# The first eight products of a split-precision layer stack: chunk 0 in halves, the input split before chunk 1, squares in wide instructions

### Which function is being tuned?

```python
def rmsnorm(x, g):
    xf = x.astype(jnp.float32)
    y = xf * lax.rsqrt(jnp.mean(xf * xf, axis=-1, keepdims=True) + RMS_EPS)
    return (y * g.astype(jnp.float32)).astype(x.dtype)

def gmlp_shortconv_mixer(h, w_in, w_s, b_s, conv_w, w_out):
    proj = h @ w_in
    a_u, a_v, g_b, g_c, b_x = jnp.split(proj, [...], axis=-1)
    a_u = jax.nn.gelu(a_u)
    a_v = jax.nn.gelu(a_v)
    # a_v: layer norm over its 1024 features, then mixed over the tokens
    ...

h = x
for layer in range(DEPTH):
    hn = rmsnorm(h, norm_mix_pre[layer])
    mix = gmlp_shortconv_mixer(hn, ...) if layer % 2 == 0 else dilated_attention_mixer(hn, ...)
    h = h + rmsnorm(mix, norm_mix_post[layer])
    f = squared_relu_mlp(rmsnorm(h, norm_mlp_pre[layer]), w_up[layer], w_down[layer])
    h = h + rmsnorm(f, norm_mlp_post[layer])
# two more layers (three kinds of attention side by side) follow
```

### Which lines change?

Chunk 0 is loaded and split in two halves, between the quarters of the input. All input blocks are split ahead of chunks 1 and 2. The input's squares are made by two instructions over eight blocks each, and VectorE sums each with one reduction into `sum_sq` and `turned`; GpSimd no longer takes part in the sum. Product 0 does the high and low matmuls of its first half ahead of those of its second. The sum over the features stays inside product 2, the spread moves from matmul 4 to matmul 2 of product 3, and the transposes move into the products as hooks, up to two products later. On VectorE the scale is computed after the weights of chunk 4 are split.

```diff
 # loads
             for part in range(4):
                 ...
                 if part == 0:
-                    load(0, 0)
+                    sp.dma_start(raw[:, 0, 0:half], stream[0, :, 0:half]).then_inc(sem("first_landed"), 16)
+                if part == 1:
+                    sp.dma_start(raw[:, 0, half:], stream[0, :, half:]).then_inc(landed[0], 16)
 # TensorE
-            product(0, 0, xs, ready=lambda kt: pe.wait_ge(sem("xs_ready"), kt + 1))
+            pe.wait_ge(sem("first_high"), 1)
+            for part in range(2):
+                if part:
+                    pe.wait_ge(high_ready, 1)
+                for kt in range(part * KB // 2, (part + 1) * KB // 2):
+                    pe.wait_ge(sem("xs_ready"), kt + 1)
+                    high_unit(0, kt, xs)
+                pe.wait_ge(low_ready if part else sem("first_low"), 1)
+                for kt in range(part * KB // 2, (part + 1) * KB // 2):
+                    mm = low_unit(0, kt, xs, kt == KB - 1)
+            mm.then_inc(product_done, 1)
+
+            def stat_of_input():
+                pe.wait_ge(sem("tables_landed"), 16)
+                pe.wait_ge(sem("square_added"), KB)
+                sum_over_features([sum_sq[:, :], turned[:, :]], "stat_done")
+
             product(1, 1, xs)
-            pe.wait_ge(sem("tables_landed"), 16)
-            product(2, 2, xs, hooks={12: lambda: stat_pre(0, 0)})
+            product(2, 2, xs, hooks={12: stat_of_input})
...
-            product(3, 3, xs, hooks={4: lambda: spread(0)})
-            for j in range(3):
-                turn_av(j)
-            for j in range(4, A_BLOCKS):
-                product(j, j % 4, xs)
-                turn_av(j - 1)
+            product(3, 3, xs, hooks={2: lambda: spread(0), 14: lambda: turn_av(0)})
+            product(4, 0, xs, hooks={4: lambda: turn_av(1), 14: lambda: turn_av(2)})
+            for j in range(5, A_BLOCKS):
+                product(j, j % 4, xs, hooks={14: lambda: turn_av(j - 2)})
 # ScalarE
+            act.wait_ge(sem("half_set"), 1)
+            nc.scalar.activation(sq[:, 0, 0:TB], minus_half[:, :], ACT.Copy)
...
             for b in range(KB):
                 if b % 4 == 0:
                     act.wait_ge(sem(f"x_landed_{b // 4}"), 16)
-                if b in FIRST_SPLITS:
-                    high(FIRST_SPLITS.index(b), FIRST_SPLITS.index(b))
                 input_high(0, b)
+                if b == 3:
+                    act.wait_ge(sem("first_landed"), 16)
+                    nc.scalar.activation(w_high[:, 0, 0:half], raw[:, 0, 0:half], ACT.Copy).then_inc(sem("first_high"), 1)
+                if b == 7:
+                    act.wait_ge(landed[0], 16)
+                    nc.scalar.activation(w_high[:, 0, half:], raw[:, 0, half:], ACT.Copy).then_inc(high_ready, 1)
+            high(1, 1)
             high(2, 2)
-            for b in range(KB):
-                square(h[:, b, :], b, b, lambda: None)
+            for part in range(2):
+                k = part * KB // 2
+                nc.scalar.activation(x_squares[:, k:k + KB // 2, :], h[:, k:k + KB // 2, :], ACT.Square)\
+                    .then_inc(sem("squared"), KB // 2)
...
             for j in range(A_BLOCKS):
                 corr_out(j, j % 4)
                 ahead(j, j % 4)
-                act.wait_ge(sem("av_scaled"), j + 1)
-                ...
                 if j:
-                    copy_av(j - 1)
+                    gelu_av(j - 1)
+                if j > 1:
+                    copy_av(j - 2)
 # GpSimd
-            add_squares(squares_pre(0))
             root(0)
 # VectorE
             for b in range(KB):
-                if b in FIRST_SPLITS:
-                    low(FIRST_SPLITS.index(b), FIRST_SPLITS.index(b))
                 xs_low(0, b)
+                # after b == 3 and b == 7: the low part of one half of chunk 0
+                ...
+            low(1, 1)
             low(2, 2)
-            norm_scale(0, 0, 0)
+            for part, to in enumerate((sum_sq, turned)):
+                k = part * KB // 2
+                dve.wait_ge(sem("squared"), k + KB // 2)
+                V.tensor_reduce(to[:, :], x_squares[:, k:k + KB // 2, :].rearrange("p k t -> p t k"), AXIS_X, ALU.add)\
+                    .then_inc(sem("square_added"), KB // 2)
...
             for j in range(A_BLOCKS):
                 sum_halves(j, j % 4)
-                dve.wait_ge(sem("av_gelu"), at(j - 1))
-                scale_by(scaled[:, j % 2, :], j, j, scale_pre[:, :], "av_scaled")
+                if j > 1:
+                    scale_av(j - 1)
                 ahead(j, j % 4)
+                if j == 1:
+                    norm_scale(0, 0, 0)
+                    scale_av(0)
+            scale_av(A_BLOCKS - 1)
```

More of the change, by code:

```diff
@@ L75 @@
 NORM_GROUPS = [(0, 1), (1, 1)] + [(b, 2) for b in range(2, KB, 2)]
-FIRST_SPLITS = [2, 8]
 STAT_AT, SPREAD_AT = 0, 8
@@ L125, in build @@
         xs = sb("xs", [P, KB, 2, TOKENS], F32R)
+        with nc.sbuf_tensor("x_squares", [P, KB, TOKENS], F32) as x_squares:
+            pass
         inner = sb("inner", [P, KB, 2, TOKENS], F32R)
@@ L254, in _ @@
             sp.dma_start(col[:, :], columns).then_inc(sem("columns_landed"), 16)
+            half = UNITS * P // 2
             for part in range(4):
@@ L476, in gating @@
                 c = A_BLOCKS + 4 * j
-                product(c, 0, xs)
+                product(c, 0, xs, hooks={12: lambda: turn_av(A_BLOCKS - 2)} if first else None)
                 if first:
@@ L856, in copy_av, with gelu_av @@
                     .then_inc(sem("av_copied"), 1)
-            for j in range(A_BLOCKS):
-                corr_out(j, j % 4)
-                ahead(j, j % 4)
+            def gelu_av(j):
                 act.wait_ge(sem("av_scaled"), j + 1)
@@ L864, in _ @@
                     .then_inc(sem("av_gelu"), 1)
+            for j in range(A_BLOCKS):
+                corr_out(j, j % 4)
+                ahead(j, j % 4)
                 if j:
-                    copy_av(j - 1)
+                    gelu_av(j - 1)
+                if j > 1:
+                    copy_av(j - 2)
+            gelu_av(A_BLOCKS - 1)
+            copy_av(A_BLOCKS - 2)
             def gating(j, first):
@@ L1291, in _, with scale_av @@
             dve.wait_ge(sem("columns_landed"), 16)
+            half = UNITS * P // 2
             for b in range(KB):
-                if b in FIRST_SPLITS:
-                    low(FIRST_SPLITS.index(b), FIRST_SPLITS.index(b))
                 xs_low(0, b)
-            low(2, 2)
-            norm_scale(0, 0, 0)
+                if b == 3:
+                    dve.wait_ge(sem("first_high"), 1)
+                    V.tensor_tensor(w_low[:, 0, 0:half], raw[:, 0, 0:half], w_high[:, 0, 0:half], ALU.subtract)\
+                        .then_inc(sem("first_low"), 1)
+                if b == 7:
+                    dve.wait_ge(high_ready, 1)
+                    V.tensor_tensor(w_low[:, 0, half:], raw[:, 0, half:], w_high[:, 0, half:], ALU.subtract)\
+                        .then_inc(low_ready, 1)
+            low(1, 1)
+            low(2, 2)
+            for part, to in enumerate((sum_sq, turned)):
[3 more added lines that the diff above has]
+                    .then_inc(sem("square_added"), KB // 2)
+            def scale_av(j):
+                dve.wait_ge(sem("av_gelu"), at(j - 1))
+                scale_by(scaled[:, j % 2, :], j, j, scale_pre[:, :], "av_scaled")
             for j in range(A_BLOCKS):
                 sum_halves(j, j % 4)
-                dve.wait_ge(sem("av_gelu"), at(j - 1))
-                scale_by(scaled[:, j % 2, :], j, j, scale_pre[:, :], "av_scaled")
+                if j > 1:
+                    scale_av(j - 1)
                 ahead(j, j % 4)
+                if j == 1:
+                    norm_scale(0, 0, 0)
+                    scale_av(0)
+            scale_av(A_BLOCKS - 1)
             def gating(j, first):
```

### What does the profiler show before the change?

How to read it: one execution, slowest core, us unless ns; L and a number is a source line. 1 busy time by engine, 2 the same in 40 slices (tenths; PEclk the granted TensorE clock), 3 DMA queues, 4 the chain that set the end, 5 groups by cost and what they waited for, 6 DMA issues and landing times.

```text
span 3191.0 us, 50316 instructions
## 1 busy us (share of the span) xinstructions
PE 3054.0 (96%) x17552; PEld 2660.9 (83%) x17552; DVE 2115.3 (66%) x2969; ACT 1591.5 (50%) x2364; POOL 270.1 (8%) x206
## 2 busy tenths in 40 slices
PE   7999899999999899999999999999899998899997
PEld 6888788888888788887888888887788877788876
DVE  4776765756566677765756666665878655878655
ACT  5445544434444565555434444445657454657454
POOL 1002300000001300003000000003100003100003
PEclk9999999999999999999999999999999999999998
DMA  5555455555555344444555555554344434444434
GB/s 204 184 184 189 151 188 185 193 187 186 192 187 185 135 176 167 169 169 145 193 189 186 192 188 185 193 188 171 134 170 147 157 136 156 146 168 149 146 140 164
DMA packets 76413, 548.23 MB, mean 172 GB/s; under 512 B 8464, under 2 KB 8976, under 8 KB 10384
## 3 DMA queue, kind: packets, MB, share of 16 engines
q1 hardware_dynamic: 76304, 546.81, 47.7%
HBM read 544.68 MB, written 2.10 MB: 171 GB/s over the span
## 4 chain that ended last, share of the span: by engine, by line
PE 34%; issue 12%; POOL 3%; DVE 3%; ACT 1%; DMA 0%; POOLq 0%; DVEq 0%; ACTq 0%; SPq 0%
PE acc L285 20%; PE acc L292 10%; POOL sum_sq L1077 3%; PE acc L667 1%; PE score L385 1%; DVE w_low L1119 1%; DVE h L1175 0%; PE acc L674 0%; ACT w_high L719 0%; DVE step L1170 0%; PE head_out L412 0%; ACT swapped L818 0%; POOL small L1083 0%; PE score L393 0%; POOL sum_sq L1072 0%
## 5 line engine op out<-in xcount | busy, mean ns | idle before, releaser
L1119 DVE TENSOR_TENSOR w_low<-raw,w_high 128x2048 fp32r<-128x2048 f32 x514 | 1175.9, 2288 | 343.4 <-ACT w_high L719 343.0
L285 PE MATMUL acc<-xs,w_high 128*128 128x512 f32 x4962 | 1268.9, 400 | 50.3 <-DVE xs L1154 31.8
L285 PEld LDWEIGHTS acc<-xs,w_high 128*128 128x128 f32 x4962 | 921.2, 191 | 258.2 <-DVE xs L1154 39.0
L719 ACT ACTIVATE w_high<-raw 128x2048 fp32r<-128x2048 f32 x515 | 979.9, 1903 | 29.8 <-DMA raw<-stream 28.9
L729 ACT ACTIVATE corr<-acc 128x256 f32<-128x256 f32 x512 | 195.5, 382 | 1230.8 <-PE acc L292 1201.0
L285 PE MATMUL acc<-inner,w_high 128*128 128x512 f32 x3072 | 736.3, 391 | 2.8 <-DVE inner L1192 2.8
L292 PE MATMUL acc<-xs,w_low 128*128 128x256 f32 x4962 | 689.3, 285 | 0.9 <-DVE w_low L1119 0.9
L292 PEld LDWEIGHTS acc<-xs,w_low 128*128 128x128 f32 x4962 | 661.5, 194 | 25.1 <-DVE w_low L1119 1.4
L285 PEld LDWEIGHTS acc<-inner,w_high 128*128 128x128 f32 x3072 | 564.0, 188 | 112.6 <-DVE inner L1192 3.7
L1128 DVE TENSOR_TENSOR y<-acc,corr 128x256 f32<-128x256 f32 x408 | 172.3, 422 | 398.5 <-ACT corr L729 397.1
L292 PEld LDWEIGHTS acc<-inner,w_low 128*128 128x128 f32 x3072 | 393.7, 191 | 15.1
(11 more groups left out here) (141 smaller groups left out, 1339.1 us busy)
## 6 DMA issues: line engine op xcount, KB each, us to landing
raw<-stream SPq DMA_DIRECT2D x515, 1024.0 KB, 4.8
h<-x_t SPq DMA_DIRECT2D x4, 512.0 KB, 7.9
out<-h SPq DMA_DIRECT2D x4, 512.0 KB, 2.6
consts<-tables SPq DMA_DIRECT2D x1, 960.0 KB, 16.5
branch<-w_spatial SPq DMA_DIRECT2D x1, 512.0 KB, 17.3
branch<-b_spatial SPq DMA_DIRECT2D x1, 512.0 KB, 18.1
prob_t<-lambdas SPq DMA_DIRECT2D x1, 256.0 KB, 18.2
col<-columns SPq DMA_DIRECT2D x1, 136.0 KB, 2.1
```

Source lines behind the costliest of these rows:

```text
L285: nc.tensor.matmul(acc[s][:, :], w_high[:, s, kt * P:(kt + 1) * P], x[:, kt, :, :], start=(kt == first_of[0]), stop=False, skip_group_chec ...
L719: nc.scalar.activation(w_high[:, s, 0:units * P], raw[:, s, 0:units * P], ACT.Copy)\
L1119: V.tensor_tensor(w_low[:, s, 0:units * P], raw[:, s, 0:units * P], w_high[:, s, 0:units * P], ALU.subtract).then_inc(low_ready, 1)
```

### What were the times without the change?

| what | value |
|---|---|
| time, median of three executions | 3194.34 us (3192.07 to 3197.99) |
| span of the profiled execution | 3191.0 us |
| its mean granted TensorE clock | 0.984 |
| TensorE matmul busy | 3054.0 us, 96% of the span |
| VectorE busy | 2115.3 us, 66% |
| ScalarE busy | 1591.5 us, 50% |
| GpSimd busy | 270.1 us, 8% |
| TensorE busy from 10.0 to 26.5 us | 10.98 of 16.50 us |
| TensorE busy from 26.5 to 53.7 us | 20.24 of 27.20 us, granted clock 0.93 |
| TensorE busy from 53.7 to 79.0 us | 25.30 of 25.30 us, granted clock 0.94 |
| TensorE busy from 79.0 to 120.0 us | 41.00 of 41.00 us, granted clock 1.00 |

### What was expected?

TensorE's waits before product 8 were taken as the bound: its start moving from 78.39 to near 63 us, with about 1 us for a lower clock, gains some 14.5 us, giving 3179.5 us, range 3174 to 3188.

### Faster or slower?

New time over old: 0.9966, so close to no change.

| what | before | after |
|---|---|---|
| time, median of six executions each | 3196.0 us (3191.23 to 3198.14) | 3183.9 us (3181.28 to 3187.83) |
| ratio, with its 95% interval | | 0.9966 (0.9955 to 0.9977) |
| span of the profiled execution | 3191.0 us | 3184.6 us |
| that execution's own time | | 3186.34 us |
| TensorE's first matmul / product 8 begins | 10.40 / 78.39 us | 9.32 / 66.95 us |

The kernel is faster by 12.1 us in the medians, by 0.34% in the ratio (about 7 to 14 us). Product 8 begins 11.44 us earlier.

The account below looks back on a forecast made before the run.

Parts of the forecast that it names:

- only the first 78 us would change: Whole kernel: the change acts on the first 78 us alone; behind them TensorE has no gap, so savings reach the end.
- products 0 and 1 would end near 17.5 and 23 us: TensorE's start: input splits end near 16.5 us, product 0 near 17.5 us, product 1 near 23 us.
- the reductions would cost what a low subtraction costs: VectorE's sum of squares: a reduction over 2048 elements priced like the low subtraction, 2.28 us.
- product 2 would find its sum at 25.5 us: Product 2 on TensorE: sum of squares there near 25.5 us, just as wanted; product 2 ends near 29 us.
- product 3 would stand some 5 us at the spread: Product 3's second matmul: scale taken up after chunk 4's weights, about 32 us, diagonal 3.0 us later; some 5 us standing.
- product 8 would begin 28 us behind the spread: After the diagonal: product 3 ends near 40 us, four more products at 5.73 us put product 8 near 63 us.
- the lower granted clock would cost about 1 us: TensorE: about 1 us allowed for a lower granted clock, leaving some 14.5 us gained.
- the two chains: Before product 8: input splits waiting behind whole chunks, and squares added singly by GpSimd, together lose about 22 us.

Follow-up runs that it names:

- both waits gone: Changed kernel with reductions reading in a row (wrong values) and the scale computed ahead of chunk 4's low part on VectorE; median 3180.53 us, ratio 0.9951.

### Why was the prediction right, and which terms were off?

The main cause of the gain is the sum of the input's squares, complete at 30.24 instead of 37.85 us, together with the new order behind it, which takes the transposes out of TensorE's way. Product 8 began at 66.95 us instead of 78.39, and the kernel took 3183.9 instead of 3196.0 us. With the squares alone put back on GpSimd (which also holds up ScalarE's work on the next weights), product 8 began at 73.28 us and the kernel took 3190.3 us; with the order alone put back, 72.23 us and 3188.1 us; with the first splits alone put back, 68.99 us and 3185.1 us. At product 10, behind which the orders no longer differ, undoing the three one by one costs 6.3, 4.7 and 2.0 us, in sum 13.1 for a gain of 10.9. So some of what one part wins is there only with another in place: the first splits bring product 1 forward by 7.1 us, and most of that is spent at the wait for the sum.

- That only the first 78 us would change, and that all saved there would reach the end, held within what can be measured: 10.9 us at product 10, 12.1 us (7 to 14) in the medians. The forecast was a gain of some 14.5 us, to 3179.5 us, from a start of product 8 near 63 us and 1 us for the clock; product 8 began at 66.95 us, 3 us later than these two make.
- That products 0 and 1 would end near 17.5 and 23 us was right to a microsecond: products 1 and 2 began at 18.13 and 23.81 us.
- That the reductions would cost what a low subtraction costs, 2.28 us each, and that product 2 would find its sum at 25.5 us, was wrong. They took 3.93 and 3.59 us, the sum was there at 30.24 us, and TensorE stood 3.67 us for it. With the same elements read in a row they took 2.28 and 2.27 us, and the sum was there at 27.50 us: about 2.7 us of the delay are the stride of 1 KB between the values that are added. The other 2 us are a late start: chunk 1 could be rounded only from 16.16 us (the forecast had 14.99), and both reductions stood on VectorE behind the low parts of chunks 1 and 2, done at 22.88 us. The Trainium skill, "SBUF — State Buffer", section "Door 1: The DMA port swizzle", says that "each access that crosses to a new line pays a penalty" (its lines are 16 bytes); the measured 3.93 and 3.59 us at the stride, against 2.28 and 2.27 us in a row, agree.
- That product 3 would stand some 5 us at the spread, because VectorE takes up the scale only behind the weights of chunk 4, hardly showed: it stood 0.37 us, as product 2 had stood instead. With the reductions in a row it did stand, 4.31 us. But its time was off as well: in that run the weights of chunk 4, landed by 29.85 us, took 1.92 us to round and 2.29 us to subtract, so VectorE came to the scale at 34.0 us, where the forecast had 32, and the spread came at 36.39 us, where it had 35.
- That product 8 would begin 28 us behind the spread was 1.3 us too little: it took 29.35 us (37.60 to 66.95), and 29.34 with both waits gone. The forecast's 5.73 us for a product is a mean of two products with one set of transposes; products 5 to 7, each with one set inside, took 5.80 to 5.83 us, and product 4, with two, 6.03.
- That the lower granted clock would cost about 1 us was too little. In the changed kernel the clock was 0.50 behind the wait in product 2, where 4 high and 16 low matmuls took 2.05 + 3.27 us; with both waits gone they took 1.17 + 2.06 us. With the eight small matmuls of the sum ahead of them, from the sum to product 3, the stretch took 6.65 us (30.39 to 37.04) against 3.80 us (27.46 to 31.26), 2.9 us more. The Trainium skill, "TensorE: Matmul & The Clock Gate", section "What's actually happening", has two states, 1.2 GHz for an idle and 2.4 GHz for a busy engine; the granted 0.50 and 1.00 agree with them.

So the direction and the two chains held, and the failed step is the wait in product 2, which the forecast had at nothing: the sum came 4.7 us later than forecast, TensorE stood 3.67 us for it, and the matmuls at half clock behind it took 2.9 us more, so that the spread came at 37.60 instead of 35 us. That the total came as near as it did is partly luck, since about 6 us were forecast to be lost in another place, 5 at the spread and 1 to the clock. Mending the reductions' price alone gave nothing back (product 8 at 67.38 us), because the second wait stood behind the first. Only with the reductions in a row and the scale ahead of chunk 4 did product 8 begin at 61.81 us, and the kernel took 3180.5 us. Reductions in a row add the wrong values, so the two runs with them tell only what the access pattern costs; what it would cost ScalarE to write the squares in that order is not shown.

### What carries over to other kernels?

When several waits follow each other on the engine that sets the pace, taking one away can hand its time to the next; write down when each of them would release the engine, and price a change by the next one. Look behind each wait for the granted clock too, since the matmuls that follow may run at half speed, and not behind long waits alone. A reduction over blocks is priced by the stride between the values it adds, and a look at one such row of the profile is safer than the row of an elementwise instruction of the same size.

### What was not expected of the hardware?

- VectorE's reduction of 128x2048 float32 values into 128x256 took 3.58 to 3.93 us with the added values 1 KB apart, and 2.27 to 2.28 us with them in a row; a subtraction of two 128x2048 operands takes 2.28 us.
- Behind waits of 1.30 and 1.74 us at the spread (squares on GpSimd; first splits put back) 12 high matmuls took 3.10 and 3.11 us, the full-speed price; behind 4.31 us of waiting they took 4.65 us. But with the old order put back, three waits of 0.95, 0.57 and 2.24 us between 39.7 and 46.2 us were followed by a granted clock of 0.50 (48 to 52 us), and 16 high matmuls took 6.45 us instead of 3.90: there, short waits in a row cost the clock as the long wait did.
- ScalarE's two wide instructions (128x2048 each) took 3.70 us together, where 16 squares and GpSimd's additions, alternating, had taken 16 us: GpSimd's 14 additions took 12.14 us, 0.87 us each.
